# Emptying copies and residuals before the weight split that runs ahead of them

### Which function is being tuned?

```python
# two layers of the first block
a, u, v, gate = split(h @ in_w)                # even; the odd layer: gq, gk, gv, glr, sq, sk, sv, gate
y = concat([pool_mixer(a), spatial_gating(u, v)]) * silu(gate)      # odd: gla(...), stick_breaking(...)
x = x + gate_res * (y @ out_w)                 # out_w is 2048 x 1024: the residual
# second block
z = rmsnorm(h) @ w_in
merged = sigmoid(z_ga) * (attention(z) @ w_attn_up) + sigmoid(z_gr) * (rwkv7(z) @ w_rwkv_up)
h = h + rmsnorm(merged @ w_out)
f = square(relu(rmsnorm(h) @ w_ff_in)) @ w_ff_out      # 1024 x 4096, then 4096 x 1024
h = h + rmsnorm(f)
h = h + rmsnorm((p @ w_ple) * sigmoid(h @ w_ple_gate))
```

### What was edited?

In the walk that each engine makes, a job outside the kinds gate, relu2 and ple_gate is now emptied before `split_to`; in those three kinds the split still comes first, and the second call finds nothing left to do. TensorE's own walk has no `split_to` and is as before. Jobs with a `project` entry are as before too.

```diff
+SPLIT_FIRST = ("gate", "relu2", "ple_gate")
...
             for kind, what in schedule:
                 if kind == "job":
+                    if split_to is not None and jobs[what]["kind"] in SPLIT_FIRST:
+                        split_to(last_unit[what] + SPL)
+                    job_part(what)
                     if split_to is not None:
                         split_to(last_unit[what] + SPL)
-                    job_part(what)
                 elif kind == "project":
```

### What did one profiled run look like?

How to read it: one execution, slowest core, us unless ns; L and a number is a source line. 1 busy time by engine, 2 the same in 40 slices (tenths; PEclk the granted TensorE clock), 3 DMA queues, 4 the chain that set the end, 5 groups by cost and what they waited for, 6 DMA issues and landing times.

```text
span 1166.9 us, 19745 instructions
## 1 busy us (share of the span) xinstructions
PE 1030.9 (88%) x8709; PEld 985.8 (84%) x8709; DVE 680.4 (58%) x849; ACT 550.9 (47%) x620; POOL 5.6 (0%) x12
## 2 busy tenths in 40 slices
PE   4599976999999988997996898988978899999986
PEld 4599966988999987995995798857968899999985
DVE  3686988645644456865668762314545566456455
ACT  2235433445636987534653322225762655345353
POOL 0100000000000000000000000000000000000000
PEclk8599988999999999997997897757978999999998
DMA  9798556644363434764362121101322536655520
GB/s 302 227 290 288 180 181 208 225 147 145 109 191 99 145 109 128 251 221 128 114 200 85 39 72 40 42 32 47 135 81 90 181 109 195 207 180 195 181 74 37
DMA packets 165585, 172.35 MB, mean 148 GB/s; under 512 B 3984, under 2 KB 162124, under 8 KB 165372
## 3 DMA queue, kind: packets, MB, share of 16 engines
q1 hardware_dynamic: 162380, 164.41, 44.1%
q10 hardware_dynamic: 3120, 6.69, 1.7%
HBM read 170.03 MB, written 1.05 MB: 147 GB/s over the span
## 4 chain that ended last, share of the span: by engine, by line
PE 49%; DVE 8%; ACT 4%; issue 3%; DVEq 0%; ACTq 0%
PE pj L2194 35%; ACT w_hi L746 1%; PE m_all L1940 1%; PE m_all L1941 1%; PE m_all L2048 1%; PE m_all L1714 1%; PE m_all L2075 1%; PE pj L2153 1%; DVE w_lo L1155 1%; PE pj L2014 1%; PE m_all L1708 1%; PE m_all L1869 1%; PE pj L2154 1%; PE pj L2155 1%; DVE work L1358 1%
## 5 line engine op out<-in xcount | busy, mean ns | idle before, releaser
L1155 DVE TENSOR_TENSOR w_lo<-raw,w_hi 128x2048 fp32r<-128x2048 f32 (+1 forms) x135 | 303.9, 2254 | 170.6 <-ACT w_hi L746 170.2
L2194 PE MATMUL pj<-h_hi,w_hi 128*128 128x256 f32 (+1 forms) x1184 | 341.9, 289 | 20.8 <-DVE h_lo L1159 10.0
L2194 PE MATMUL pj<-h_lo,w_hi 128*128 128x256 f32 (+1 forms) x1184 | 336.2, 284 | 0.0
L2194 PE MATMUL pj<-h_hi,w_lo 128*128 128x256 f32 (+1 forms) x1184 | 335.8, 284 | 0.0
L746 ACT ACTIVATE w_hi<-raw 128x2048 fp32r<-128x2048 f32 (+1 forms) x135 | 253.4, 1879 | 128.1 <-PE pj L2194 76.8
L2194 PEld LDWEIGHTS pj<-h_hi,w_hi 128*128 128x128 f32 (+1 forms) x1184 | 227.2, 192 | 26.8 <-issue 15.3
L2194 PEld LDWEIGHTS pj<-h_lo,w_hi 128*128 128x128 f32 (+1 forms) x1184 | 227.2, 192 | 0.3
L2194 PEld LDWEIGHTS pj<-h_hi,w_lo 128*128 128x128 f32 (+1 forms) x1184 | 226.8, 192 | 0.2
L2194 PE MATMUL pj<-y_hi,w_hi 128*128 128x256 f32 x648 | 184.0, 284 | 9.4 <-DVE work L1621 4.5
L2194 PE MATMUL pj<-y_lo,w_hi 128*128 128x256 f32 x648 | 183.0, 282 | 0.0
L2194 PE MATMUL pj<-y_hi,w_lo 128*128 128x256 f32 x648 | 182.9, 282 | 0.0
(11 more groups left out here) (338 smaller groups left out, 1305.6 us busy)
## 6 DMA issues: line engine op xcount, KB each, us to landing
raw<-in_odd_in_w_dram SPq DMA_DIRECT2D x28, 1024.0 KB, 5.3
raw<-in_ada_w_dram SPq DMA_DIRECT2D x24, 1024.0 KB, 6.0
raw<-in_w_in_dram SPq DMA_DIRECT2D x23, 1024.0 KB, 5.3
raw<-in_even_in_w_dram SPq DMA_DIRECT2D x20, 1024.0 KB, 5.4
raw<-in_w_ff_in_dram SPq DMA_DIRECT2D x16, 1024.0 KB, 5.3
raw<-in_w_ff_out_dram SPq DMA_DIRECT2D x16, 1024.0 KB, 5.2
raw<-in_even_out_w_dram SPq DMA_DIRECT2D x8, 1024.0 KB, 5.5
raw<-in_odd_out_w_dram SPq DMA_DIRECT2D x8, 1024.0 KB, 5.6
```

What stands on the lines that cost most here:

```text
L1155: V.tensor_tensor(w_lo[:, i % SPL, 0:n], raw[:, u % RAW, 0:n], w_hi[:, i % SPL, 0:n].bitcast(F32), ALU.subtract).then_inc(S(f"split{i % SP ...
L2194: m = nc.tensor.matmul(to, a_, b_, start=(s == 0 and q == 0 and (fb == 0 or not together)), stop=(s == len(steps_) - 1 and q == 2), skip_g ...
```

### How fast was the old version?

| what | value |
|---|---|
| time, median of 3 runs (lowest to highest) | 1166.98 us (1166.82 to 1167.95) |
| the profiled execution's own time | 1168.68 us |
| its span | 1166.9 us |
| TensorE busy | 1030.9 us (88%) |
| VectorE busy | 680.4 us (58%) |
| ScalarE busy | 550.9 us (47%) |
| lower part of the split (L1155, VectorE) | x135, 303.9 us, mean 2254 ns |
| upper part of the split (L746, ScalarE) | x135, 253.4 us, mean 1879 ns |
| idle before the lower part, until the upper | 170.2 us |
| idle before the upper part, until a job's matmuls (L2194) | 76.8 us |

### Faster or slower?

Run time went up by 9.8%.

The changed kernel takes 1281.35 us (median; 1280.34 to 1282.46) against 1167.08 us: a ratio of 1.0978, 95% interval 1.0959 to 1.0997, or 114.3 us more. The prediction had 1245 us and a range that ended at 1280.

A forecast was written before the change was run, and what follows sets the result against it. The prediction took TensorE to set the pace where the change acts. To 1167.08 us it added 56 us of stops, 8 us at normalisations and some 15 us of clock, for 1245 us, range 1215 to 1280.

The forecast's parts named there:

- the one that was forecast: At the end of two-unit jobs: nothing beyond their own units is split, so TensorE stops; 56 us on the path.
- The length of the stops: TensorE's stops: 4.8 us at four feed-forward second-product jobs, about 5.6 at three, 3.4 at six residuals; 56 us.
- The clock term: On TensorE: idle time lowers the clock; by one stretch's share, 2.3 us beside 9.5 us idling, some 15 us.
- it just fits: One-unit jobs: copy, upper and lower part take about 4.8 us against 5.40 us; copies add nothing to a little, no term.
- The normalisations: Normalisations behind two-unit products find one or two splits ahead of their sums: an estimated 8 us.
- the sum: Whole kernel: 56 us of stops, 8 us at normalisations and some 15 us of clock, giving 1245 us.

### Why was the prediction wrong in size?

**The main cause was the one that was forecast: a job of two weight units that is emptied before the split leaves TensorE without a split unit.** TensorE can use a unit of weights only when ScalarE has made its upper part and VectorE its lower part, the split; a job's sums are emptied out of their bank after its last matmul. With only the 16 two-unit jobs (residuals and both halves of the feed-forward's second product) put back to splitting first, the kernel took 1190.54 us instead of 1281.35, and 1167.08 before the change. With one unit kept ahead of the emptying and the rest behind it, it took 1185.99 us: the depth of the look-ahead decided, not the order as such. The walk splits up to two units beyond a job. Before the change this happened while the job ran; after it, at its end, and for a job of two units the one before it had looked ahead no further than these two.

**The length of the stops was right.** The prediction had TensorE stop for 4.8 us behind a job of the first half of the feed-forward's second product, 5.6 behind one of the second half, 3.4 behind a residual: 56 us. The gaps on TensorE are 4.86, 4.00 (four short matmuls of another step ran in this stop), 4.86, 4.86; 5.62, 5.62, 5.67; and 3.41, 3.34, 3.34 in each of the two series of residuals, together 56 us. Summing the rows of one chain (emptying, upper part, lower part) from the profile before gave that.

**The clock term was too small, because it was charged to idle time and not to stops.** The prediction took one stretch with a single long stop, found 2.3 us of slower matmuls (2.2 by its own rows) beside 9.5 us of idling, and scaled that share to all idle time: 15 us. But matmuls were slower behind 12 of these 13 stops, the short ones too: in the 3 us behind each the granted clock was 0.50 to 0.71, and 1.00 behind the other one. Behind a stop of 4.86 us the granted clock was 0.50, the lower of the two levels (1.2 of 2.4 GHz), for the first 2.8 us, and the matmuls started 0.21 us apart instead of 0.12. 13 stops at 2 us or so each are nearer 25 us. With 12 of the stops filled with matmuls that lead nowhere, the same kernel took 1260.85 us, 20.5 us less. By the lag between the traces (how much later the same matmul starts in the changed kernel) the two series of residuals and the two halves of the feed-forward's second product cost 81 us, 56 of stops and 25 of slower matmuls. The Trainium skill (TensorE: Matmul & The Clock Gate, section "HAM oscillation — how this bites in real kernels") describes a kernel in which each tile's wait puts the next one back to the slow clock, so that the price is paid once per wait, and half of the slow time is lost. The trace agrees behind 12 of the 13 stops: behind the one of 4.86 us, half of the slow 2.8 us is 1.4 us, and the job there took 12.75 us instead of 11.20.

**The step "it just fits" for copies failed.** The prediction set the copy out of the bank, the upper and the lower part of the next split (4.8 us) against the job of one unit that runs meanwhile, and gave the jobs that are only copied out "nothing to a little" and no term. It took 5.40 us for that job, the step between two splits on ScalarE; half of the 11.20 us of a job of two units is 5.60. With the copies alone put back to splitting first the kernel took 1256.94 us: they cost 24.4 us. Three places show why a margin of less than a microsecond is not enough. At the kernel's first job only that job's own unit had been split, and TensorE stood for 4.47 us. Behind the short job `glr`, which has 16 columns and runs for 2.7 us, the split cannot fit. And where steps of the layer stand in ScalarE's queue, the emptying itself is late, and so is the split that now follows it. ScalarE, then VectorE, then TensorE around the last two of these (the emptying is L1048, the steps L828 to L832):

```profile
303.22 0.60 ACT L1048 ACTIVATE spare<-pj 128x512 f32<-128x512 f32 x1 [4.80 <-PE pj L2197]
303.71 1.91 ACT L749 ACTIVATE w_hi<-raw 128x2048 fp32r<-128x2048 f32 x1
...
347.61 1.06 ACT L832 ACTIVATE spare<-spare 128x1024 f32<-128x1024 f32 x1 [2.97 <-DVE spare L1303]
348.57 0.58 ACT L1048 ACTIVATE spare<-pj 128x512 f32<-128x512 f32 x1
349.05 1.91 ACT L749 ACTIVATE w_hi<-raw 128x2048 fp32r<-128x2048 f32 x1
```
```profile
305.65 2.29 DVE L1158 TENSOR_TENSOR w_lo<-raw,w_hi 128x2048 fp32r<-128x2048 f32 x1 [6.91 <-ACT w_hi L749]
...
351.06 4.50 DVE L1158 TENSOR_TENSOR w_lo<-raw,w_hi 128x2048 fp32r<-128x2048 f32 x2 [0.48 <-ACT w_hi L749]
```
```profile
308.04 0.55 PE L2197 MATMUL pj<-h_hi,w_hi 128*128 128x256 f32 x1 [2.06 <-issue]
...
353.45 0.55 PE L2197 MATMUL pj<-h_hi,w_hi 128*128 128x256 f32 x1 [3.21 <-issue]
```

TensorE starts at 308.04 and 353.45, each time about 0.1 us after a lower part ends (307.94; half of the pair at 351.06). Not all copies paid: over eight jobs, most of them beside the steps of the gated linear attention, the lag between the two traces stays at about 36.2 us. Beside the stick-breaking steps that follow it grows to 40.6 us over five jobs, and with the copies put back it does not grow there (15.8 us throughout).

**The normalisations were about right.** An estimated 8 us were set for splits that stand ahead of their sums; the lag grows by 3.9 us at the one behind the feed-forward, and by 1.3 and 1.2 us at two others. This was read from two traces and not tried by itself.

**In one place the change saved time, which the sum left out.** Behind the pooling jobs TensorE waits for their emptying on VectorE, which stood behind other sums and a split before the change and stands ahead of them after it. The stop fell from 9.23 to 3.17 us, kernel before and changed kernel:

```profile
185.77 0.58 PE L2194 MATMUL pj<-h_hi,w_hi 128*128 128x256 f32 x1 [9.23 <-DVE work L1682]
```
```profile
189.24 0.58 PE L2197 MATMUL pj<-h_hi,w_hi 128*128 128x256 f32 x1 [3.17 <-DVE work L1685]
```

By the lag, 4.5 of these 6.1 us are lost again over the next four jobs. This too was read from two traces and not tried by itself.

So what the sum missed is above all 24.4 us of copies and some 10 us of clock; with both, 78 + 34 = 112 us, near the measured 114.3.

### What carries over to other kernels?

Count a look-ahead in what the consumer still has when the refilling engine starts, not in units ahead: if a job eats two units and the refill waits for its end, two units of look-ahead are none. In an in-order queue, put the refill that keeps the bottleneck fed ahead of any wait for the bottleneck's own result, at least for the one unit that it needs next. When a stop of TensorE is priced, count the stops as well as their length, since the matmuls behind each one may run slower for a while.

### What did the runs show of the hardware that was not expected?

Short stops of TensorE also cost clock, and not always. Behind a stop of 2.06 us (to 308.04) the granted clock was 0.50, but ahead of that stop stood 2.7 us of products with 16 columns only. With full-width products ahead, it was 0.58 behind a stop of 2.62 us (to 331.44) and 1.00 behind one of 3.34 us (to 251.59). Busy time of the 3 us behind each, changed kernel; the two levels are 0.50 and 1.00, and a value between them is a mean over both:

```profile
308.04:311.00 2.96, 2.96 (x14) 2.96 (x15) 2.29 (x1) 0.16 (x1) 0.00 (x0) 0.50 0.63 173
...
331.44:334.40 2.96, 2.96 (x16) 2.96 (x17) 2.14 (x1) 0.00 (x0) 0.00 (x0) 0.58 0.62 176
...
251.60:254.50 2.90, 2.90 (x25) 2.90 (x25) 2.09 (x1) 0.00 (x0) 0.00 (x0) 1.00 0.62 188
```

The slow stretch is not of one length either: of two jobs of the second half of the feed-forward's second product, each behind a stop of 5.62 us, one took 14.22 us and the other 12.97. What decides between these was not tried.
